# An encoder layer with 32 experts: SwiGLU moved behind three weight remainders, row numbers computed on GpSimd

**Profiler page.** How to read it: one execution, slowest core, us unless ns; L and a number is a source line. 1 busy time by engine, 2 the same in 40 slices (tenths; PEclk the granted TensorE clock), 3 DMA queues, 4 the chain that set the end, 5 groups by cost and what they waited for, 6 DMA issues and landing times.

```text
span 2389.8 us, 35306 instructions
## 1 busy us (share of the span) xinstructions
PE 2272.7 (95%) x11366; PEld 1544.4 (65%) x11367; DVE 1504.2 (63%) x1924; ACT 1092.8 (46%) x1105; POOL 745.0 (31%) x494
## 2 busy tenths in 40 slices
PE   8999999999999779899999999999999999999996
PEld 4444554787888657676666666666666666666765
DVE  3123333535344578877777777776787676787885
ACT  2112233423231146655555555655564555555654
POOL 1123121000000126363333633353444433363353
PEclk9999999999999879999999999999999999999998
DMA  5412110233333369998877878887898888788985
GB/s 199 112 27 78 44 44 10 80 97 88 95 120 121 144 229 334 336 302 294 278 262 270 299 265 309 286 281 270 295 327 262 280 289 272 267 296 287 332 304 184
DMA packets 205429, 517.97 MB, mean 217 GB/s; under 512 B 18816, under 2 KB 85888, under 8 KB 205376
## 3 DMA queue, kind: packets, MB, share of 16 engines
q1 hardware_dynamic: 189248, 470.57, 55.1%
q0 software_dynamic: 16128, 46.67, 9.0%
HBM read 480.94 MB, written 32.05 MB: 215 GB/s over the span
## 4 chain that ended last, share of the span: by engine, by line
PE 78%; DVE 11%; issue 5%; ACT 3%; DMA 2%; ACTq 1%; POOL 0%; DVEq 0%; SPq 0%; POOLq 0%
PE psum L1662 13%; PE psum L1664 11%; PE psum L1663 11%; PE psum L1485 7%; PE psum L1429 7%; PE psum L1673 5%; DVE w_lo L1225 4%; PE psum L1507 4%; PE psum L1506 4%; PE psum L1505 3%; DVE st L1253 2%; DMA ring<-in_w_down 1%; ACT w_hi L807 1%; PE psum L1591 1%; PE psum L1715 1%
## 5 line engine op out<-in xcount | busy, mean ns | idle before, releaser
L1225 DVE TENSOR_TENSOR w_lo<-ring,w_hi 128x2048 fp32r<-128x2048 f32 x384 | 865.6, 2292 | 65.8 <-ACT w_hi L807 63.5
L807 ACT ACTIVATE w_hi<-ring 128x2048 fp32r<-128x2048 f32 x384 | 723.0, 1919 | 142.7 <-DMA ring<-in_w_down 94.8
L1662 PE MATMUL psum<-w_hi,xT_hi 128*128 128x512 f32 x992 | 419.9, 423 | 62.1 <-DVE w_lo L1225 59.0
L1663 PE MATMUL psum<-w_lo,xT_hi 128*128 128x512 f32 x992 | 403.0, 406 | 0.0
L1664 PE MATMUL psum<-w_hi,xT_lo 128*128 128x512 f32 x992 | 402.8, 406 | 0.0
L601 POOL TENSOR_SCALAR pick<-iota_bf,slot_col 128x256 bf16<-128x256 bf16 x252 | 399.3, 1595 | 4.4 <-DVE slot_col L1238 4.4
L607 POOL DMA_INDIRECT xg<-h_rows,idx_new x33 | 70.0, 2121 | 833.7 <-DVE idx_new L1219 808.5
L1662 PEld LDWEIGHTS psum<-w_hi,xT_hi 128*128 128x128 f32 x992 | 193.4, 195 | 178.9 <-DVE w_lo L1225 82.2
L1662 PE MATMUL psum<-w_hi,aT_hi 128*128 128x512 f32 x544 | 228.3, 420 | 9.4 <-DVE aT_lo L1262 6.3
L1664 PEld LDWEIGHTS psum<-w_hi,xT_lo 128*128 128x128 f32 x992 | 193.3, 195 | 47.5
L1663 PEld LDWEIGHTS psum<-w_lo,xT_hi 128*128 128x128 f32 x992 | 194.5, 196 | 40.9
(11 more groups left out here) (298 smaller groups left out, 3000.4 us busy)
## 6 DMA issues: line engine op xcount, KB each, us to landing
ring<-in_w_gate SPq DMA_DIRECT2D x256, 512.0 KB, 5.0
ring<-in_w_up SPq DMA_DIRECT2D x256, 512.0 KB, 6.4
ring<-in_w_down SPq DMA_DIRECT2D x256, 512.0 KB, 6.1
ring<-in_w_in SPq DMA_DIRECT2D x44, 512.0 KB, 5.1
ring<-in_x SPq DMA_DIRECT2D x16, 512.0 KB, 3.4
ring<-in_w_in SPq DMA_DIRECT2D x6, 1024.0 KB, 7.7
vb<-oT SPq DMA_DIRECT2D x16, 256.0 KB, 10.5
ring<-in_w_oc SPq DMA_DIRECT2D x16, 256.0 KB, 3.0
```

What stands on the lines that cost most here:

```text
L807: e.activation(w_hi[:, hs, :], ring[:, slot, :], ACT.Copy).then_inc(g_hi, 1)
L1225: e.tensor_tensor(w_lo[:, hs, :], ring[:, slot, :], w_hi[:, hs, :].bitcast(F32), ALU.subtract).then_inc(g_lo, 1)
L1662: e.matmul(dst, hi, w_up, start=start, stop=False)
L1663: e.matmul(dst, hi, w_rest, start=False, stop=False)
```

**Timings so far.**

| | before |
|---|---|
| median of 3 runs | 2390.82 us (2390.14 to 2392.67) |
| profiled execution | 2391.59 us, span 2389.8 us |
| TensorE (PE) busy | 2272.7 us, 95% |
| VectorE (DVE) busy | 1504.2 us, 63% |
| ScalarE (ACT) busy | 1092.8 us, 46% |
| GpSimd (POOL) busy | 745.0 us, 31% |
| mean granted TensorE clock | 0.975 |
| DMA | 517.97 MB, mean 217 GB/s |

**Computes.**

```python
# x (1024, 1024): mixer and neighbourhood attention, merge, residual; then the expert layer:
logits = h @ w_router + b_router                   # 32 experts
top_v, top_i = lax.top_k(logits, 4)
gates = softmax(top_v)
...
def expert_block(idx, gate, e):                    # rows of the tokens that chose expert e
    xb = xt[idx]
    g = minimum(xb @ w_gate[e] + b_gate[e], 7.0)
    u = clip(xb @ w_up[e] + b_up[e], -7.0, 7.0)
    act = g * sigmoid(1.702 * g) * (u + 1)         # SwiGLU
    return (act @ w_down[e] + b_down[e]) * gate[:, None]
x = x + segment_sum(y_rows, row_token)
```

**Patch.** On VectorE, SwiGLU of a pass leaves the end of a turn of the loop and goes behind the first three remainders of the next turn. The arithmetic that turns the sums into row numbers goes to GpSimd; VectorE copies the sums out of PSUM. Before the loop ends, ScalarE now also rounds the next turn's second chunk, and its sigmoid waits for the clamped gate alone; the extra block's clamp goes ahead of it. Ahead of the loop, the loads of the first two weight chunks are issued before the last store of normalized rows, and TensorE's first pass waits for each half of its transposed rows apart.

```diff
--- before.py
+++ after.py
@@ -311,7 +311,7 @@
         g_gu = sem("g_gu"); g_ev = sem("g_ev"); g_sig = sem("g_sig"); g_mul = sem("g_mul"); g_act = sem("g_act")
         g_atr = sem("g_atr"); g_ahi = sem("g_ahi"); g_alo = sem("g_alo"); g_d = sem("g_d"); g_y = sem("g_y")
         g_xtr = sem("g_xtr"); g_xhi = sem("g_xhi"); g_xlo = sem("g_xlo")
-        g_base = sem("g_base"); g_col = sem("g_col"); g_pick = sem("g_pick"); g_imm = sem("g_imm"); g_ich = sem("g_ich"); g_rows = sem("g_rows")
+        g_base = sem("g_base"); g_col = sem("g_col"); g_pick = sem("g_pick"); g_imm = sem("g_imm"); g_ich = sem("g_ich"); g_sums = sem("g_sums"); g_calc = sem("g_calc"); g_rows = sem("g_rows")
         g_shift = sem("g_shift"); g_copy = sem("g_copy"); g_free = sem("g_free")
         g_gat = sem("g_gat"); g_gatb = sem("g_gatb"); g_sc = sem("g_sc"); g_scb = sem("g_scb")
         held = sem("held")
@@ -429,6 +429,16 @@
             for n in range(10, NI):
                 load_item(n)
 
+            wg = A["w_gate"].rearrange("e (k p) n -> p e k n", p=P)
+            wu = A["w_up"].rearrange("e (k p) n -> p e k n", p=P)
+            wd = A["w_down"].rearrange("e (k p) n -> p e k n", p=P)
+
+            def load_gate_up(p, c0, k, ex):
+                _, slot, _, _ = chunk_at(p, c0)
+                for j, w in enumerate((wg, wu)):
+                    src = w[:, bass.ds(ex, 1), k:k + 1, :].rearrange("p e k n -> p (e k n)")
+                    e.dma_start(ring[:, slot, D * j:D * j + D], src).then_inc(g_w[slot], 16)
+
             for t in range(TT):
                 if t == 0:
                     e.wait_ge(oev, pairs)
@@ -438,6 +448,10 @@
                     e.dma_start(xe[1], A["x"][P:2 * P, :]).then_inc(xe_in[1], 16)
                 e.wait_ge(e_x1, 2 * t + 2)
                 e.dma_start(out[P * t:P * t + P, :], xe[t % 2]).then_inc(x1_out[t % 2], 16)
+                if t == TT - 1:
+                    e.wait_ge(e_mm, 2 * TT)
+                    for k in range(2):
+                        load_gate_up(0, k, k, 0)
                 e.wait_ge(e_xn, t + 1)
                 e.dma_start(h2_rows[P * t:P * t + P, :], xn[t % 2]).then_inc(h2_out[t % 2], 16)
                 if t + 2 < TT:
@@ -446,16 +460,6 @@
                     e.dma_start(xe[t % 2], A["x"][P * (t + 2):P * (t + 3), :]).then_inc(xe_in[t % 2], 16)
 
 
-            wg = A["w_gate"].rearrange("e (k p) n -> p e k n", p=P)
-            wu = A["w_up"].rearrange("e (k p) n -> p e k n", p=P)
-            wd = A["w_down"].rearrange("e (k p) n -> p e k n", p=P)
-
-            def load_gate_up(p, c0, k, ex):
-                _, slot, _, _ = chunk_at(p, c0)
-                for j, w in enumerate((wg, wu)):
-                    src = w[:, bass.ds(ex, 1), k:k + 1, :].rearrange("p e k n -> p (e k n)")
-                    e.dma_start(ring[:, slot, D * j:D * j + D], src).then_inc(g_w[slot], 16)
-
             def load_down(p, c0, c, ex):
                 _, slot, _, _ = chunk_at(p, c0)
                 for j in range(2):
@@ -473,8 +477,7 @@
 
                 c = c0 - NSLOT
                 hold(e, g_chunk, 12 * p + (c + 1 + (c in PAIRED)))
-            e.wait_ge(e_mm, 2 * TT)
-            for k in range(MSLOT):
+            for k in range(2, MSLOT):
                 load_gate_up(0, k, k, 0)
             load_bias_gu(0)
             e.wait_ge(x1_out[0], 16 * TT // 2)
@@ -600,6 +603,23 @@
                 for t in range(many):
                     e.tensor_scalar(pick[:, t, :], iota_bf[:, :], slot_col[:, t, :], None, ALU.is_equal).then_inc(g_pick, 1)
 
+            def calculate(n, k):
+
+                hold(e, g_sums, n - 1)
+                hold(e, g_copy, 2 * n - 2)
+                i6 = islot[:, :].rearrange("p (b c) -> p b c", b=2)
+                e.tensor_tensor(itmp[:, 0, :], i6[:, :, 0], i6[:, :, 1], ALU.add)
+                e.tensor_tensor(itmp[:, 1, :], i6[:, :, 2], row_step[:, :], ALU.mult)
+                e.tensor_tensor(gsum[:, :], i6[:, :, 3], i6[:, :, 4], ALU.add).then_inc(g_calc, 1)
+                hold(e, g_calc, k + 1)
+                e.tensor_tensor(itmp[:, 2, :], itmp[:, 0, :], unit_row[:, :], ALU.mult)
+                e.tensor_tensor(itmp[:, 3, :], itmp[:, 1, :], row_base[:, :], ALU.add)
+                e.tensor_tensor(rows_new[:, 2:4], gsum[:, :], i6[:, :, 5], ALU.add).then_inc(g_calc, 1)
+                hold(e, g_calc, k + 2)
+                e.tensor_tensor(rows_new[:, 0:2], itmp[:, 2, :], itmp[:, 3, :], ALU.add).then_inc(g_calc, 1)
+                hold(e, g_calc, k + 3)
+                e.tensor_copy(idx_new[:, :], rows_new[:, 0:2]).then_inc(g_rows, 1)
+
             def gather(n, first):
                 hold(e, g_rows, n + 1)
                 if not first:
@@ -627,6 +647,7 @@
             e.wait_ge(table_ok, 1)
             n_loop = e.value_load(table[0:1, 2 * NT:2 * NT + 1], min_val=1, max_val=MAX_PASSES)
             with e.Fori(0, n_loop) as p:
+                calculate(p + 2, 3 * p)
                 gather(p + 2, False)
                 with e.If(p > 0):
                     scatter(p)
@@ -813,7 +834,7 @@
                     e.activation(hi[:, 4 * i:4 * i + 4, :], bank[at + i][:, :].rearrange("p (k t) -> p k t", k=4), ACT.Copy).then_inc(g_xhi, 1)
 
             def sigmoid(n, hb):
-                hold(e, g_ev, 2 * n + 2)
+                hold(e, g_ev, 2 * n + 1)
                 with e.If(hb > 0):
                     e.activation(stb[:, :], gtb[:, :], ACT.Sigmoid, scale=ALPHA)
                 e.activation(st[:, :], gt[:, :], ACT.Sigmoid, scale=ALPHA).then_inc(g_sig, 1)
@@ -848,6 +869,7 @@
             e.wait_ge(table_ok, 1)
             n_loop = e.value_load(table[0:1, 2 * NT:2 * NT + 1], min_val=1, max_val=MAX_PASSES)
             hb0 = e.value_load(table[0:1, NT:NT + 1], min_val=0, max_val=1)
+            round_weights(0, 8 + 1, False)
             sigmoid(0, hb0)
             with e.Fori(0, n_loop) as p:
                 e.wait_ge(g_warm, 1 + p)
@@ -855,15 +877,14 @@
                 e.activation(warm[:, :], half[:, 0:1], ACT.Sigmoid).then_inc(g_warm, 1)
                 hb = e.value_load(table[0:1, bass.ds(p + NT, 1)], min_val=0, max_val=1)
                 hbn = e.value_load(table[0:1, bass.ds(p + (NT + 1), 1)], min_val=0, max_val=1)
-                for k in range(1, 3):
-                    round_weights(p, 8 + k, False)
+                round_weights(p, 8 + 2, False)
                 with e.If(p > 0):
                     hbl = e.value_load(table[0:1, bass.ds(p + (NT - 1), 1)], min_val=0, max_val=1)
                     y_out(p, hbl)
-                for k in range(3, 6):
+                for k in range(3, 7):
                     round_weights(p, 8 + k, False)
                 act_rows(p, hb, 4, 7)
-                for k in range(6, GU_CHUNKS):
+                for k in range(7, GU_CHUNKS):
                     round_weights(p, 8 + k, False)
                 for c in range(3):
                     round_weights(p, 16 + c, False)
@@ -871,10 +892,10 @@
                 round_weights(p, 16 + 3, False)
                 round_rows(p + 2, xT_hi, xTb, 0, 2)
                 round_weights(p, 12 + 8, False)
+                round_weights(p, 12 + 9, False)
             hbl = e.value_load(table[0:1, bass.ds(n_loop + (NT - 1), 1)], min_val=0, max_val=1)
             hbe = e.value_load(table[0:1, bass.ds(n_loop + NT, 1)], min_val=0, max_val=1)
-            for c in range(1, 3):
-                round_weights(n_loop, 8 + c, False)
+            round_weights(n_loop, 8 + 2, False)
             act_rows(n_loop, hbe, 0, 2)
             y_out(n_loop, hbl)
             round_weights(n_loop, 8 + 3, False)
@@ -1219,6 +1240,12 @@
                 e.tensor_tensor(idx_new[:, :], itmp[:, 2, :], itmp[:, 3, :], ALU.add).then_inc(g_rows, 1)
                 e.sem_inc(g_ich, 1)
 
+            def row_sums(n, at):
+
+                e.wait_ge(g_imm, n + 1)
+                e.wait_ge(g_rows, n)
+                e.tensor_copy(islot[:, :], bank[at][:, 0:12]).then_inc(g_sums, 1)
+
             def rest_of_weights(p, c0):
                 at, slot, hs, _ = chunk_at(p, c0)
                 e.wait_ge(g_hi, at + 1)
@@ -1238,11 +1265,11 @@
                 e.tensor_scalar(slot_col[:, :, :], slot_of[:, :, bass.ds(ex, 1)], base[:, 0:1], None, ALU.add).then_inc(g_col, 1)
 
             def evacuate(n, hb):
-                e.wait_ge(g_gu, 2 * n + 1)
-                e.tensor_scalar(gt[:, :], psum[:, 0:D], LIMIT, None, ALU.min).then_inc(g_ev, 1)
+                hold(e, g_gu, 2 * n + 1)
                 with e.If(hb > 0):
                     e.tensor_scalar(gtb[:, :], bank[6][:, 0:QD], LIMIT, None, ALU.min)
                     e.tensor_scalar(utb[:, :], bank[6][:, QD:2 * QD], LIMIT, -LIMIT, ALU.min, ALU.max)
+                e.tensor_scalar(gt[:, :], psum[:, 0:D], LIMIT, None, ALU.min).then_inc(g_ev, 1)
                 e.wait_ge(g_gu, 2 * n + 2)
                 e.tensor_scalar(ut[:, :], psum[:, D:2 * D], LIMIT, -LIMIT, ALU.min, ALU.max).then_inc(g_ev, 1)
 
@@ -1354,22 +1381,23 @@
```

(22 more changed lines are left out.)

**After the run.** Change in run time: +3.7%.

The changed kernel takes 2480.57 us (2477.22 to 2481.72) against 2391.74 us: the ratio is 1.0369, with a 95% interval from 1.0351 to 1.0387. It is slower by 89 us. The mean granted TensorE clock fell from 0.975 to 0.965.

A forecast was written before the change was run, and what follows sets the result against it. The prediction took TensorE to bound the expert loop, held up by VectorE's remainders. Some 30 us of waits and some 18 us from the clock, together 48 us, gave 2,342 us, between 2,302 and 2,386 us.

The forecast's parts named there:

- a first remainder about 4 us earlier: Where one pass ends and the next begins: moving SwiGLU and eight short instructions off VectorE starts the first remainder sooner.
- some 30 us less of waits for remainders: In the expert loop: some 30 of TensorE's 60 us of waits for a remainder of the weights would end.
- some 18 us from the clock: In the expert loop: fewer TensorE waits leave its clock high, estimated as half of 0.025 of 1,500 us.
- the price of GpSimd's arithmetic: At the loop's pass change: eight instructions in four dependent steps, about 5 us, close to when TensorE asks.
- the forecast sum: Over the expert loop: shorter waits for remainders and a higher clock, together 48 us gained.
- The way to the other side: After TensorE's first chunk: arithmetic of 9 us and more means some 3 us waiting in 31 passes, about 2,430 us; slower at 0.07.
- The weights arrive no faster: In the stretch from 900 to 1000 us: DMA engines 0.94 busy at 331 GB/s, so not all waiting time comes back.

**Why the prediction was wrong.**

The main cause of the loss: in every turn of the loop TensorE waits, behind its first chunk, until GpSimd has finished the row numbers, 99.6 us in 31 waits that the kernel before did not have, with a lower clock behind them. GpSimd needs 9.56 us in the median for its eight tiny instructions, because each that meets a VectorE remainder (2.29 us, two inputs in SBUF) finishes only when that ends. With this one wait put on VectorE's copy of the sums instead, and all else as in the change, the kernel took 2341.4 us rather than 2480.57 us.

- **The gain was there, about as forecast, once that wait was gone.** The prediction reckoned with a first remainder about 4 us earlier, some 30 us less of waits for remainders, and some 18 us from the clock. In the median over the turns the first remainder starts 1.2 us behind the last remainder of the gathered rows, before 4.3 us: some 3 us earlier. The waits for remainders fell from 60.3 to 31.3 us in the changed kernel, and to 31.4 us in the run without the wait for row numbers. That run was 52 us below the kernel before (48 were forecast), with the clock at 0.985. That its time is within 1 us of the 2,342 us predicted is partly luck: it is another kernel than the one forecast, and the gain was 4 us larger.
- **The step that failed is the price of GpSimd's arithmetic, and with it TensorE's wait for the row numbers, for which the forecast sum held nothing.** The prediction took 557 ns, a `pow` on one number per partition from the stretch ahead of the loop, multiplied it by eight, put the arithmetic at about 5 us, and gave a slower result 7 in 100. At 5 us it would have been in time: TensorE comes to the wait 6.8 us behind the copy of the sums in the mean of the turns, and the numbers are finished 9.4 us behind it. The 557 ns say nothing of the price here: with VectorE held back the eight took 1.90 us, about 0.19 us each, and beside the remainders 9.56 us, up to 2.24 us each. VectorE runs four remainders nearly without a gap at this point, 9 us in all, in the kernel before as after the change: as long as the arithmetic stood ahead of them on VectorE they did not touch it, and on GpSimd it runs beside them.
- **The way to the other side was named, at too small a chance.** The prediction said that at 9 us and more TensorE would wait some 3 us in each of 31 turns. It was 9.56 us and 99.6 / 31 = 3.2 us. The time given for it, about 2,430 us, was short by 50 us. It fits 2,342 us and 31 times 3 us, and so held the forecast gain from the clock; the mean granted clock fell from 0.975 to 0.965 instead. Behind a wait of 4.95 us the clock was at 0.50, and 16 products took 3.64 us instead of 1.92 us.
- **The sum that was measured.** Waits: +99.6 for row numbers, -29.0 for remainders, +71 us. Clock, an estimate from the mean: (1 - 0.965) x 2475 less (1 - 0.975) x 2390 is +27 us. Together 98 us against 89 us measured. The estimate for the clock is on the high side, since the mean also counts stretches in which TensorE only waits (5 us at 0.79 with 0.81 us of work in the turn shown).
- **"The weights arrive no faster" was wrong.** From 900 to 1000 us the prediction took 331 GB/s and a DMA share of 0.94 for a limit. With the arithmetic back on VectorE and the rest of the change in place the same stretch ran at 355 GB/s and 0.98, with TensorE busy 98.61 us of 100.
- **The rival cause fell.** SwiGLU's new place could have cost the time, by late remainders and a late release of the ring that holds the weights. ScalarE waits longer for the ring in the changed kernel (407.9 us for chunks from w_up, before 42.8). In the run without the wait for row numbers it still waits 255.1 us, and that run is 52 us faster than the kernel before. That the wait is for the most part slack of an engine that now runs ahead is my reading of this, not shown.

The parts do not add up. All of the change but the arithmetic on GpSimd gives 2327.26 us (-66), the arithmetic on GpSimd alone 2683.17 us (+290), both together +89. The waits for row numbers are 264.9 us with SwiGLU in its old place and 99.6 us in its new one, 8.5 and 3.2 us in a turn. The traces split these 5.3 us, in the mean of the turns and counted from the end of the copy of the sums: GpSimd's numbers are finished after 13.7 us against 9.4 us, which is 4.3 us, and TensorE comes to the wait after 5.8 us against 6.8 us, which is 1.0 us. So most of it is GpSimd's own time: with SwiGLU ahead of the remainders, more of its instructions run beside remainders. The rest lies in when the sums are copied against TensorE's work.

The Trainium skill, "SBUF — State Buffer", section "Who interferes with whom", says that a VectorE instruction with two SBUF inputs contends with a GpSimd instruction that reads SBUF. Its section "SBUF: two separate sides" says that whichever of the two starts first holds the port pair they share for its whole instruction, and that the other blocks. This case's traces agree for GpSimd: 0.19 us free against up to 2.24 us beside a remainder of 2.29 us, each held-up instruction ending with the VectorE instruction beside it. That VectorE is held up in turn is not shown here: its remainders took 2298 ns in the mean, before 2292 ns.

**What to carry to other kernels.**

Before work goes to GpSimd, look at what VectorE will run at that moment: if those are instructions with two inputs in SBUF, as here, price a tiny GpSimd instruction beside one at up to its length. For a chain that is the upper end: eight instructions took 9.56 us and 13.42 us here, not 8 x 2.29 us, since some fit into the gaps. Then look at who waits for the result, and whether that wait needs the result at all or only an earlier event; here the bank was free as soon as the sums were copied. Add the lower clock to the price of a TensorE wait such as this one: behind 4.95 us of it, 16 products took 1.7 us longer.

**What was not expected of the hardware.**

A GpSimd instruction on 128 x 2 numbers took 0.19 us with VectorE still and up to 2.24 us beside its remainders, while the remainders kept their length (2292 ns mean before, 2298 ns after). Two of them started in one gap of 0.27 us between two remainders.
